# Prompt attention of a two-layer streaming encoder: value product with stationary values, flipped sign, deferred normalisation

## The chip, the core and the metric

One Trainium2 chip, of which one core runs the whole program. The metric is the device time of one execution in microseconds, the median of several runs. Engines are named as in the profile: PE multiplies matrices (PEld loads its weights), DVE is VectorE, ACT ScalarE, POOL GpSimd, SP issues DMAs.

## What is computed

An inference step of two layers: a gated recurrence with a feed-forward, then sparse attention with a feed-forward, for 1024 prompt frames and 8 running streams of 16 frames. The change touches the attention of the second layer. For each query frame an indexer has chosen keys; with the rest masked, attention is a softmax over the chosen keys. Per query head, cut from the reference:

```python
qg = qb.reshape(B, blk, N_KV_HEADS, N_GROUPS, HEAD_DIM)
logits = jnp.einsum('btkgd,btskd->btkgs', qg, kg, preferred_element_type=F32) * scale
logits = jnp.where(valid[:, :, None, None, :], logits, -jnp.inf)
p = jax.nn.softmax(logits, axis=-1).astype(vg.dtype)
o = jnp.einsum('btkgs,btskd->btkgd', p, vg)
```

There are 16 query heads and 4 key-value heads of 64 dimensions. All data are float32.

## The kernel before

The program runs its phases one after the other, with a barrier between them: recurrence, feed-forward, projections, `select_phase` (index scores and part of the choice of keys), `attend_prompt_phase`, `attend_sample_phase`, output projection, feed-forward, final norm. Inside a phase every engine has its own instruction stream, in the order in which the code issues it, and the streams meet at semaphores.

`attend_prompt_phase` walks over 64 blocks: 8 tiles of 128 query frames (t = 0 to 7) times 8 head pairs (j). Tile t sees (t+1) x 128 keys. A block has two halves, its two heads, on partitions 0 to 63 and 64 to 127 of queries and keys. A unit is one half of one block, numbered u = 2n + half. For each unit:

- PE, `scores` (L1620 to L1622): three single-pass products for each piece of up to 512 keys (queries and keys are split in a high and a low part), on 64 rows of the array, into one bank for each piece.
- DVE, L1747: adds the mask (bfloat16, {0, -1e30}), writes the masked scores `probs` and the maximum of each piece; L1752 merges two maxima, L1754 negates: `neg_max`, which counts `maxed`.
- ACT, L1695: exponential with that bias in place, with the sum `total`; counts `exped`.
- PE, `turn` (L1631): transposes the probabilities in groups of 128 keys into two banks; ACT, L1688, copies them to `probs_t`, one copy a bank.
- PE, `values` (L1643): for each group of 128 keys the turned probabilities are the weights (128 x 128) and the values move (64 columns); a float32 product is two instructions. Query frames come out on the partitions.
- DVE, `invert` (L1737): reciprocal of the sum. ACT, L1702: copies the product to `o`, scaled by it. After both halves PE turns `o` (L1649), and ACT copies it to `o_t` (L1668).

DVE has a second task in between: `take_top` issues the remaining steps of the choice of keys for later tiles and for the sample streams (L1341 MAX and L1339 replace, in turn). A table `steps_by` says how many steps stand behind each unit's mask step; it weighs tile t by t + 3.

The order on PE, of the loop over n, is for each half: turn(n-1), scores(n), in the first half the output turn of n-2, values(n-1). On ACT for each half: copy(n-1), exponential(n), output copy of n-2 (first half), scaled copy (n-1). `scores(n, half)` waits for `maxed` of the same half of n-1, `turn` for `exped` and for the copy before, `values` for its own copy.

`attend_sample_phase` does the like in 16 units over 2176 keys; there DVE's L1938 takes the maxima of five chunks, a reduction joins them (L1941) and L1943 negates.

## Time and profile before

| | us |
|---|---|
| median of 3 runs | 4241.05 |
| lowest and highest | 4238.36, 4254.41 |
| span of the profiled execution | 4256.5 |
| of it prompt attention, from its first score product | 648.6 |

The page gives for each engine the busy time and its share of the span, and in 40 slices the busy tenths, with the clock that was granted to PE in tenths of full speed (2.4 GHz). A line of windows gives a stretch (from:to in us from the span's start, and its length), then busy us and number of instructions of PE, PEld, DVE, ACT and POOL, then the granted clock, the share of the DMA engines and GB/s. Groups give busy us, mean ns of one instruction, idle time ahead of them and what ended it. A timeline gives start, duration, engine, line, what is written from what, and how many instructions were merged in the row.

### The profile page before, as it was taken

The page shows a single profiled execution, that of the slowest core. Times are in us where ns is not written, and L with a number is a line of the kernel's source. Part 1 is how long each engine was busy: PE and PEld are TensorE (multiplying, and loading weights), DVE is VectorE, ACT ScalarE, POOL GpSimd, SP SyncE. Part 2 cuts the span into 40 slices and gives each one's busy share as a digit, 9 for nine tenths or more (in the row PEclk, how much of TensorE's full clock was granted, in tenths as well). Part 3 has the DMA queues.
Part 4 walks back from the last instruction along what each step waited for, and adds up shares of the span by engine and source line. Part 5 has one row for each costly group of instructions (what it writes and reads, how often), then busy time and mean ns, then how long its engine had stood idle before and what let it go on. Part 6 is the DMA issues. An engine that isn't in the chain of part 4 may idle for free. (4 is left out here: it accounts for less than half of the span.)

```text
span 4256.5 us, 57639 instructions
## 1 busy us (share of the span) xinstructions
PE 3965.5 (93%) x20761; PEld 3571.6 (84%) x20777; DVE 2283.6 (54%) x3818; ACT 1126.7 (26%) x2017; POOL 220.7 (5%) x300
## 2 busy tenths in 40 slices
PE   6999999987999999979978899999888899999998
PEld 5988888876999999969963678888447799999997
DVE  5455555545444444454477888877223444444445
ACT  4322222213111111122133433333332311112111
POOL 2000000003000000020000000000000200000000
PEclk8888888869999999999958555555999999999999
DMA  2111011001111111111212000000431011111111
GB/s 85 36 36 36 32 36 37 31 11 42 40 45 36 50 40 40 42 42 66 74 44 84 16 6 6 1 1 1 175 148 40 27 40 45 45 36 46 40 45 57
DMA packets 58083, 187.32 MB, mean 44 GB/s; under 512 B 6960, under 2 KB 23344, under 8 KB 53488
## 3 DMA queue, kind: packets, MB, share of 16 engines
q1 hardware_dynamic: 53184, 165.22, 11.2%
q0 software_dynamic: 4656, 18.65, 1.4%
q8 instruction: 178, 2.92, 0.3%
q14 instruction: 65, 0.53, 0.0%
HBM read 164.28 MB, written 19.57 MB: 43 GB/s over the span
## 5 line engine op out<-in xcount | busy, mean ns | idle before, releaser
L205 PE MATMUL ff0lin<-ff0h_hi,ff0w_hi 128*128 128x384 f32 x1056 | 356.1, 337 | 23.7 <-POOL ff0h_lo L163 15.4
L205 PE MATMUL ff1lin<-ff1h_hi,ff1w_hi 128*128 128x384 f32 x1056 | 356.7, 338 | 21.7 <-POOL ff1h_lo L163 13.8
L206 PE MATMUL ff1lin<-ff1h_lo,ff1w_hi 128*128 128x384 f32 x1056 | 356.1, 337 | 0.0
L207 PE MATMUL ff1lin<-ff1h_hi,ff1w_lo 128*128 128x384 f32 x1056 | 355.6, 337 | 0.0
L206 PE MATMUL ff0lin<-ff0h_lo,ff0w_hi 128*128 128x384 f32 x1056 | 355.2, 336 | 0.0
L207 PE MATMUL ff0lin<-ff0h_hi,ff0w_lo 128*128 128x384 f32 x1056 | 354.8, 336 | 0.0
L1643 PEld LDWEIGHTS ap_bank<-at_v,ap_probs_t 128*128 128x128 f32 x1152 | 258.6, 331 | 36.4 <-ACT ap_probs_t L1688 20.4
L205 PE MATMUL hg_lin<-hg_h_hi,hg_w_hi 128*128 128x384 f32 x768 | 271.1, 353 | 16.1 <-POOL hg_h_lo L163 14.2
L1643 PE MATMUL ap_bank<-at_v,ap_probs_t 128*128 128x64 f32 x1152 | 269.1, 418 | 10.2 <-ACT ap_probs_t L1688 10.1
L206 PE MATMUL hg_lin<-hg_h_lo,hg_w_hi 128*128 128x384 f32 x768 | 265.0, 345 | 0.0
L207 PE MATMUL hg_lin<-hg_h_hi,hg_w_lo 128*128 128x384 f32 x768 | 264.4, 344 | 0.0
L205 PEld LDWEIGHTS ff0lin<-ff0h_hi,ff0w_hi 128*128 128x128 f32 x1056 | 199.9, 189 | 26.1 <-POOL ff0h_lo L163 16.0
L205 PEld LDWEIGHTS ff1lin<-ff1h_hi,ff1w_hi 128*128 128x128 f32 x1056 | 200.6, 190 | 24.2 <-POOL ff1h_lo L163 14.4
L207 PEld LDWEIGHTS ff1lin<-ff1h_hi,ff1w_lo 128*128 128x128 f32 x1056 | 200.7, 190 | 0.0
L206 PEld LDWEIGHTS ff1lin<-ff1h_lo,ff1w_hi 128*128 128x128 f32 x1056 | 200.6, 190 | 0.0
L206 PEld LDWEIGHTS ff0lin<-ff0h_lo,ff0w_hi 128*128 128x128 f32 x1056 | 200.1, 190 | 0.0
L207 PEld LDWEIGHTS ff0lin<-ff0h_hi,ff0w_lo 128*128 128x128 f32 x1056 | 200.1, 189 | 0.0
L970 DVE TENSOR_TENSOR x<-x,ff1lin 128x384 f32<-128x384 f32 x264 | 141.2, 553 | 101.8 <-PE ff1lin L207 99.4
L970 DVE TENSOR_TENSOR x<-x,ff0lin 128x384 f32<-128x384 f32 x264 | 141.1, 553 | 101.8 <-PE ff0lin L207 99.4
L1695 ACT ACTIVATE ap_probs<-ap_probs,ap_neg_max 128x128 f32<-128x128 f32 (+7 forms) x128 | 99.2, 775 | 323.4 <-DVE ap_neg_max L1754 323.3
L205 PE MATMUL ff1lin<-ff1y_hi,ff1w_hi 128*128 128x384 f32 x528 | 180.0, 341 | 2.5 <-DVE ff1w_lo L199 2.5
L205 PE MATMUL ff0lin<-ff0y_hi,ff0w_hi 128*128 128x384 f32 x528 | 180.0, 341 | 2.5 <-DVE ff0w_lo L199 2.5
(328 smaller groups left out, 8767.4 us busy)
## 6 DMA issues: line engine op xcount, KB each, us to landing
ff0raw<-in_weights SPq DMA_DIRECT2D x66, 512.0 KB, 3.3
ff1raw<-in_weights SPq DMA_DIRECT2D x66, 512.0 KB, 3.2
...
```

The lines of the kernel that those rows point to most:

```text
L205: pe.matmul(out, w_hi, x_hi, start=start, stop=False)
L206: pe.matmul(out, w_hi, x_lo, start=False, stop=False)
L207: return pe.matmul(out, w_lo, x_hi, start=False, stop=stop)
L970: dve.tensor_tensor(xs, xs, lin[n % 6][:, 0:GT], ALU.add).then_inc(down_out, 1)
L1643: i = pe.matmul(ob[half][:, 0:HEAD_D], probs_t[:, half, c * P:(c + 1) * P], v_sb[:, c, col:col + HEAD_D], start=c == 0, stop=c == t)
L1695: act.activation(probs[:, half, 0:keys], probs[:, half, 0:keys], ACT.Exp, bias=neg_max[:, half], accum_out=total[:, half]).then_inc(exped, 1)
```

## The change

In prompt attention:

- The stored queries are scaled by the negative of the old scale, the mask is {0, +2^100}, DVE keeps the least value instead of the largest, and the exponential has scale -1 and that least value as its bias. No negation is left.
- The two pieces of a half lie side by side in one tensor of two banks, so that DVE's mask step, ACT's copy and the turns' target are one instruction or tensor over up to 1024 columns. `probs` has a second buffer for each half.
- In the value product the values are the weights (128 x 64), the turned probabilities move (128 columns), and the halves come out on partitions 0 to 63 and 64 to 127 of one bank: the output is already turned. Both halves are issued at the block's end, group by group in turn. ACT copies the bank to `o_t`, not yet normalised.
- The sums of four blocks are kept; one reciprocal of 128 x 8 serves them, `spread_inv` (eight products with the identity) lays the inverses out along the output's layout, and DVE's `normalize` multiplies four blocks of `o_t` at once.
- In the loop over n, PE now issues scores(n) ahead of turn(n-1) in each half, and values(n-1) after both halves; ACT issues exponential(n) ahead of copy(n-1).

In sample attention the maximum becomes a minimum and the negation falls away. Shapes, tiles and the selection steps are unchanged.

```diff
@@ -49,7 +49,7 @@
-NEG = -1e30
+OFF = 2.0 ** 100
...
@@ -1205,11 +1205,11 @@
-                    copy_rows(m * 2 + (Q_SLAB + par), m * 2 + (FIRST_Q + par), 1 - par, HEAD_D ** -0.5)
+                    copy_rows(m * 2 + (Q_SLAB + par), m * 2 + (FIRST_Q + par), 1 - par, -HEAD_D ** -0.5)
...
@@ -1344,7 +1344,7 @@
-    return dve.tensor_scalar(mask, score, TAKEN * 0.7, NEG, ALU.is_gt, ALU.mult)
+    return dve.tensor_scalar(mask, score, TAKEN * 0.7, OFF, ALU.is_gt, ALU.mult)
...
@@ -1556,14 +1556,14 @@
-    probs, probs_t = take("ap_probs", [P, 2, T_PROMPT]), take("ap_probs_t", [P, 2, T_PROMPT])
+    probs, probs_t = take("ap_probs", [P, 2, 2, T_PROMPT]), take("ap_probs_t", [P, 2, T_PROMPT])
-    part_max, neg_max = take("ap_part_max", [P, 2, 2]), take("ap_neg_max", [P, 2, 1])
-    total, inv = take("ap_total", [P, 2, 1]), take("ap_inv", [P, 2, 2, 1])
-    o = take("ap_o", [P, P])
+    least = take("ap_least", [P, 2, 2, 1])
+    total, inv = take("ap_total", [P, 2, GROUP, 2]), take("ap_inv", [P, 2, GROUP, 2])
+    GROUPS = len(blocks) // GROUP
...
-        bank = [ctx.enter_context(nc.psum_tensor(f"ap_bank{n}", [P, BANK], F32)) for n in range(8)]
-        qk, tr, ob = (bank[0:2], bank[2:4]), bank[4:6], bank[6:8]
+        qk = [ctx.enter_context(nc.psum_tensor(f"ap_qk{n}", [P, 2 * BANK], F32)) for n in range(2)]
+        tr = ctx.enter_context(nc.psum_tensor("ap_tr", [P, 2 * BANK], F32))
+        ob = ctx.enter_context(nc.psum_tensor("ap_ob", [P, BANK], F32))
+        inv_rows = ctx.enter_context(nc.psum_tensor("ap_inv_rows", [P, BANK], F32))
...
@@ -1611,12 +1612,12 @@
             def scores(n, half):
...
-                    pe.wait_ge(maxed, 2 * n + half - 1)
-                for c, (a, e) in enumerate(pieces((t + 1) * P)):
-                    out, keys = qk[half][c][:, 0:e - a], (rows, j // GROUP, slice(a, e))
+                    pe.wait_ge(masked, 2 * n + half - 1)
+                for a, e in pieces((t + 1) * P):
+                    out, keys = qk[half][:, a:e], (rows, j // GROUP, slice(a, e))
...
@@ -1628,44 +1629,50 @@
...
-                    i = pe.transpose(tr[c // 4][:, c % 4 * P:(c % 4 + 1) * P], probs[:, half, c * P:(c + 1) * P], const["ident"][:, :])
+                    i = pe.transpose(tr[:, c * P:(c + 1) * P], probs[:, half, n % 2, c * P:(c + 1) * P], const["ident"][:, :])
...
-            def values(n, half):
+            def values(n):
                 t, j = blocks[n]
-                pe.wait_ge(turned_out, 2 * n + half + 1)
+                pe.wait_ge(turned_out, 2 * n + 2)
                 if n:
-                    pe.wait_ge(o_out, 2 * n + half - 1)
-                    if half:
-                        pe.wait_ge(o_copied, n)
-                col = (j // GROUP * 2 + half) * HEAD_D
+                    pe.wait_ge(o_out, n)
                 for c in range(t + 1):
-                    i = pe.matmul(ob[half][:, 0:HEAD_D], probs_t[:, half, c * P:(c + 1) * P], v_sb[:, c, col:col + HEAD_D],
-                                  start=c == 0, stop=c == t)
+                    for half in range(2):
+                        rows, col = slice(half * HEAD_D, (half + 1) * HEAD_D), (j // GROUP * 2 + half) * HEAD_D
+                        i = pe.matmul(ob[rows, n % 2 * P:(n % 2 + 1) * P], v_sb[:, c, col:col + HEAD_D],
+                                      probs_t[:, half, c * P:(c + 1) * P], start=c == 0, stop=c == t)
...
-            def turn_o(n):
-                pe.wait_ge(o_out, 2 * n + 2)
-                pe.transpose(ob[1][:, P:2 * P], o[:, :], const["ident"][:, :]).then_inc(o_turned, 1)
+            def spread_inv(g):
+                pe.wait_ge(inv_set, g + 1)
+                if g:
+                    pe.wait_ge(normed, g)
+                for j in range(GROUP):
+                    for half in range(2):
+                        rows = slice(half * HEAD_D, (half + 1) * HEAD_D)
+                        i = pe.matmul(inv_rows[rows, j * P:(j + 1) * P], spread(inv[:, g % 2, j, half:half + 1], [P, HEAD_D]),
+                                      const["ident"][:, :], start=True, stop=True)
+                i.then_inc(inv_turned, 1)
...
             for n in range(len(blocks) + 1):
                 for half in range(2):
+                    if n < len(blocks):
+                        scores(n, half)
                     if n:
                         turn(n - 1, half)
-                    if n < len(blocks):
-                        scores(n, half)
-                    if n > 1 and half == 0:
-                        turn_o(n - 2)
-                    if n:
-                        values(n - 1, half)
-            turn_o(len(blocks) - 1)
+                if n:
+                    values(n - 1)
+                if n > GROUP and n % GROUP == 1:
+                    spread_inv(n // GROUP - 1)
+            spread_inv(GROUPS - 1)
...
             def copy_out(n):
...
-                act.wait_ge(o_turned, n + 1)
-                act.activation(o_t[:, j, t * P:(t + 1) * P], ob[1][:, P:2 * P], ACT.Copy).then_inc(o_copied, 1)
+                act.wait_ge(pv_done, n + 1)
+                act.activation(o_t[:, j, t * P:(t + 1) * P], ob[:, n % 2 * P:(n % 2 + 1) * P], ACT.Copy).then_inc(o_out, 1)
...
@@ -1679,28 +1686,22 @@
...
+                    if n < len(blocks):
+                        keys, u, g = (blocks[n][0] + 1) * P, 2 * n + half, n // GROUP
+                        act.wait_ge(masked, u + 1)
+                        if n % GROUP == 0 and half == 0 and g >= 2:
+                            act.wait_ge(inv_set, g - 1)
+                        act.activation(probs[:, half, n % 2, 0:keys], probs[:, half, n % 2, 0:keys], ACT.Exp,
+                                       bias=least[:, half, n % 2], scale=-1.0,
+                                       accum_out=total[:, g % 2, n % GROUP, half:half + 1]).then_inc(exped, 1)
                     if n:
-                        t = blocks[n - 1][0]
+                        keys = (blocks[n - 1][0] + 1) * P
...
-                            act.wait_ge(pv_done, 2 * (n - 1) + half - 1)
-                        for c, (a, e) in enumerate(pieces((t + 1) * P)):
-                            i = act.activation(probs_t[:, half, a:e], tr[c][:, 0:e - a], ACT.Copy)
-                        i.then_inc(turned_out, 1)
-                    if n < len(blocks):
-                        keys = (blocks[n][0] + 1) * P
-                        act.wait_ge(maxed, 2 * n + half + 1)
-                        if n:
-                            act.wait_ge(inv_set, 2 * n + half - 1)
-                        act.activation(probs[:, half, 0:keys], probs[:, half, 0:keys], ACT.Exp, bias=neg_max[:, half],
-                                       accum_out=total[:, half]).then_inc(exped, 1)
+                            act.wait_ge(pv_done, n - 1)
+                        act.activation(probs_t[:, half, 0:keys], tr[:, 0:keys], ACT.Copy).then_inc(turned_out, 1)
...
-                    if n:
-                        act.wait_ge(pv_done, 2 * (n - 1) + half + 1)
-                        act.wait_ge(inv_set, 2 * (n - 1) + half + 1)
-                        act.activation(o[:, half * HEAD_D:(half + 1) * HEAD_D], ob[half][:, 0:HEAD_D], ACT.Copy,
-                                       scale=inv[:, (n - 1) % 2, half]).then_inc(o_out, 1)
...
@@ -1729,33 +1730,36 @@
...
-            def invert(u):
-                n, half = divmod(u, 2)
-                dve.wait_ge(exped, u + 1)
-                if n > 1:
-                    dve.wait_ge(o_out, u - 3)
-                dve.reciprocal(inv[:, n % 2, half], total[:, half]).then_inc(inv_set, 1)
+            def invert(g):
+                dve.wait_ge(exped, 2 * GROUP * (g + 1))
+                if g >= 2:
+                    dve.wait_ge(inv_turned, g - 1)
+                dve.reciprocal(inv[:, g % 2], total[:, g % 2]).then_inc(inv_set, 1)
+
+            def normalize(g):
+                t, p = divmod(g, 2)
+                dve.wait_ge(inv_turned, g + 1)
+                dve.wait_ge(o_out, GROUP * (g + 1))
+                part = o_t[:, GROUP * p:GROUP * (p + 1), t * P:(t + 1) * P]
+                dve.tensor_tensor(part, part, inv_rows[:, :].rearrange("p (j t) -> p j t", t=P), ALU.mult).then_inc(normed, 1)
...
             for n, (t, j) in enumerate(blocks):
+                keys = (t + 1) * P
...
-                    if n:
-                        dve.wait_ge(turned, u - 1)
-                    parts = pieces((t + 1) * P)
-                    for c, (a, e) in enumerate(parts):
-                        dve.tensor_tensor_reduce(out=probs[:, half, a:e], in0=qk[half][c][:, 0:e - a],
-                                                 in1=mask_p[:, mask_at(t) + a:mask_at(t) + e], scale=1.0, scalar=-3e38,
-                                                 op0=ALU.add, op1=ALU.max, accum_out=part_max[:, half, c:c + 1])
-                    dve.drain()
-                    if len(parts) == 2:
-                        dve.tensor_tensor(part_max[:, half, 0:1], part_max[:, half, 0:1], part_max[:, half, 1:2], ALU.max)
-                        dve.drain()
-                    dve.tensor_scalar(neg_max[:, half], part_max[:, half, 0:1], -1.0, None, ALU.mult).then_inc(maxed, 1)
-                    if u:
-                        invert(u - 1)
+                    if n > 1:
+                        dve.wait_ge(turned, u - 3)
+                    dve.tensor_tensor_reduce(out=probs[:, half, n % 2, 0:keys], in0=qk[half][:, 0:keys],
+                                             in1=mask_p[:, mask_at(t):mask_at(t + 1)], scale=1.0, scalar=3e38,
+                                             op0=ALU.add, op1=ALU.min, accum_out=least[:, half, n % 2]).then_inc(masked, 1)
                     take_top(steps_by[u - 1] if u else first_steps, steps_by[u])
-            invert(2 * len(blocks) - 1)
+                if n >= GROUP and n % GROUP == 0:
+                    invert(n // GROUP - 1)
+                if n >= GROUP and n % GROUP == 2:
+                    normalize(n // GROUP - 1)
+            invert(GROUPS - 1)
+            normalize(GROUPS - 1)
...
@@ -1935,12 +1939,10 @@
...
-                    dve.tensor_scalar(probs[:, p, a:e], qk[c][:, 0:e - a], 0.0, None, ALU.add, ALU.max,
-                                      accum_out=part_max[:, p, c:c + 1]).then_inc(read, 1)
+                    dve.tensor_scalar(probs[:, p, a:e], qk[c][:, 0:e - a], 0.0, None, ALU.add, ALU.min,
+                                      accum_out=part_min[:, p, c:c + 1]).then_inc(read, 1)
                 dve.drain()
-                dve.reduce_max(neg_max[:, p], part_max[:, p, :], AX.X)
-                dve.drain()
-                dve.tensor_scalar(neg_max[:, p], neg_max[:, p], -1.0, None, ALU.mult).then_inc(maxed, 1)
+                dve.tensor_reduce(least[:, p], part_min[:, p, :], AX.X, ALU.min).then_inc(maxed, 1)
...
```

How the instructions stand on PE in the last tile, from the end of one half's scores to the start of the next. `ap_bank0` and `1` are the scores of half 0, `2` and `3` of half 1, `4` and `5` hold turned probabilities, `6` and `7` outputs. Before:

```order
L1622 MATMUL ap_bank1<-ap_k_lo_11833,ap_q_hi_11830 128x512
L1649 MATMUL ap_bank7<-c_ident_50,ap_o_11838 128x128 [waits ap_o_out]
L1643 MATMUL ap_bank6<-at_v_8863,ap_probs_t_11828 128x64 [waits ap_o_out,ap_turned_out]
L1643 MATMUL ap_bank6<-at_v_8863,ap_probs_t_11828 128x64 x7
L1631 MATMUL ap_bank4<-c_ident_50,ap_probs_11827 128x128 [waits ap_turned_out,ap_exped]
L1631 MATMUL ap_bank4<-c_ident_50,ap_probs_11827 128x128 x3
L1631 MATMUL ap_bank5<-c_ident_50,ap_probs_11827 128x128 x4
L1620 MATMUL ap_bank2<-ap_k_hi_11832,ap_q_hi_11830 128x512 [waits ap_maxed]
```

and now, at the end of a block (`ap_qk0`, `ap_qk1` are the scores of the halves, `ap_tr` the turned probabilities, `ap_ob` the output):

```order
L1623 MATMUL ap_qk1<-ap_k_lo_11833,ap_q_hi_11830 128x512
L1632 MATMUL ap_tr<-c_ident_50,ap_probs_11827 128x128 [waits ap_turned_out,ap_exped]
L1632 MATMUL ap_tr<-c_ident_50,ap_probs_11827 128x128 x7
L1643 MATMUL ap_ob<-ap_probs_t_11828,at_v_8863 64x128 [waits ap_o_out,ap_turned_out]
L1643 MATMUL ap_ob<-ap_probs_t_11828,at_v_8863 64x128 x15
L1621 MATMUL ap_qk0<-ap_k_hi_11832,ap_q_hi_11830 128x512 [waits ap_masked]
L1622 MATMUL ap_qk0<-ap_k_hi_11832,ap_q_lo_11831 128x512
```

Values of half 0 stood between the two halves' scores; now the values of both halves, sixteen products, stand behind the second turn and ahead of the next block's first scores, and wait once.

On ACT in the last tile before:

```order
L1688 ACTIVATE ap_probs_t_11828<-ap_bank5 128x512
L1695 ACTIVATE ap_probs_11827,ap_total_11836<-ap_probs_11827,ap_neg_max_11835 128x1024 [waits ap_inv_set,ap_maxed]
L1668 ACTIVATE o_t_10614<-ap_bank7 128x128 [waits ap_o_turned]
L1702 ACTIVATE ap_o_11838<-ap_bank6,ap_inv_11837 128x64 [waits ap_inv_set,ap_pv_done]
L1688 ACTIVATE ap_probs_t_11828<-ap_bank4 128x512 [waits ap_pv_done,ap_turned]
L1688 ACTIVATE ap_probs_t_11828<-ap_bank5 128x512
L1695 ACTIVATE ap_probs_11827,ap_total_11836<-ap_probs_11827,ap_neg_max_11835 128x1024 [waits ap_inv_set,ap_maxed]
L1702 ACTIVATE ap_o_11838<-ap_bank7,ap_inv_11837 128x64 [waits ap_inv_set,ap_pv_done]
```

and now:

```order
L1694 ACTIVATE ap_probs_11827,ap_total_11835<-ap_probs_11827,ap_least_11834 128x1024 [waits ap_inv_set,ap_masked]
L1702 ACTIVATE ap_probs_t_11828<-ap_tr 128x1024 [waits ap_pv_done,ap_turned]
L1675 ACTIVATE o_t_10614<-ap_ob 128x128 [waits ap_pv_done]
L1694 ACTIVATE ap_probs_11827,ap_total_11835<-ap_probs_11827,ap_least_11834 128x1024 [waits ap_masked]
L1702 ACTIVATE ap_probs_t_11828<-ap_tr 128x1024 [waits ap_pv_done,ap_turned]
L1694 ACTIVATE ap_probs_11827,ap_total_11835<-ap_probs_11827,ap_least_11834 128x1024 [waits ap_masked]
```

The copy of the turned probabilities (L1688, now L1702) stood ahead of the other block's exponential (L1695, now L1694) and now stands behind it; the two scaled copies are gone.

## Rows read from the trace of the kernel before

**Rows 1.** The page, parts 1 and 2: engines' busy shares; granted clock in 40 slices.

```profile
PE 3965.5 (93%) x20761; PEld 3571.6 (84%) x20777; DVE 2283.6 (54%) x3818; ACT 1126.7 (26%) x2017; POOL 220.7 (5%) x300
...
PEclk8888888869999999999958555555999999999999
```

**Rows 2.** Windows, one a query tile: us; PE, PEld, DVE, ACT, POOL busy (x); clock; DMA; GB/s.

```profile
2329.30:2360.40 31.10, 25.90 (x97) 20.18 (x97) 20.40 (x85) 14.45 (x64) 2.35 (x1) 0.50 0.12 35
2360.40:2406.80 46.40, 39.68 (x148) 29.78 (x147) 41.50 (x121) 19.41 (x74) 2.35 (x1) 0.50 0.04 12
2406.80:2464.20 57.40, 54.90 (x196) 41.61 (x195) 51.90 (x135) 23.04 (x74) 2.35 (x1) 0.50 0.04 10
2464.20:2533.90 69.70, 69.51 (x244) 51.82 (x243) 60.39 (x130) 28.59 (x76) 2.36 (x1) 0.50 0.03 8
2533.90:2621.80 87.90, 87.90 (x341) 75.94 (x340) 74.27 (x185) 32.09 (x87) 2.36 (x1) 0.50 0.02 7
2621.80:2721.60 99.80, 99.80 (x389) 86.16 (x388) 83.64 (x187) 37.10 (x89) 2.36 (x1) 0.50 0.00 1
2721.60:2836.70 115.10, 115.10 (x437) 98.07 (x436) 89.59 (x155) 40.68 (x89) 2.35 (x1) 0.50 0.00 1
2836.70:2977.90 141.20, 138.14 (x526) 115.16 (x525) 102.85 (x164) 46.55 (x96) 0.00 (x0) 0.51 0.00 1
sum 648.60, PE 630.93 PEld 518.71 DVE 524.54 ACT 241.91 POOL 16.49; mean PE 78.87 PEld 64.84 DVE 65.57 ACT 30.24 POOL 2.06
```

**Rows 3.** Groups of instructions by line and shape, 2325 to 2979 us: busy, mean ns, idle before.

```profile
L1643 PE MATMUL ap_bank<-at_v,ap_probs_t 128*128 128x64 f32 x1152 | 269.1, 418 | 10.2 <-ACT ap_probs_t L1688 10.1
...
L1747 DVE CUSTOM_DVE_ANT_0 ap_probs<-ap_bank,mask_p 128x512 f32<-128x512 f32 x96 | 65.1, 690 | 79.1 <-PE ap_bank L1622 75.8 <-issue 3.3
...
L1688 ACT ACTIVATE ap_probs_t<-ap_bank 128x512 f32<-128x512 f32 x96 | 55.5, 595 | 64.0 <-PE ap_bank L1631 63.8
...
L1737 DVE RECIPROCAL ap_inv<-ap_total 128x1 f32<-128x1 f32 x128 | 20.9, 164 | 2.0 <-issue 1.9
L1754 DVE TENSOR_SCALAR ap_neg_max<-ap_part_max 128x1 f32<-128x1 f32 x128 | 19.7, 154 | 9.9
...
L1695 ACT ACTIVATE ap_probs<-ap_probs,ap_neg_max 128x1024 f32<-128x1024 f32 x16 | 18.4, 1148 | 57.5 <-DVE ap_neg_max L1754 57.5
```

**Rows 4.** Timeline in query tile 7: start, duration, engine, line, count.

```profile
2936.11 0.63 PE L1621 MATMUL ap_bank<-ap_k_hi,ap_q_lo 64*128 64x512 f32 x1
...
2936.53 0.62 PE L1622 MATMUL ap_bank<-ap_k_lo,ap_q_hi 64*128 64x512 f32 x1
...
2937.09 3.59 PEld L1643 LDWEIGHTS ap_bank<-at_v,ap_probs_t 128*128 128x128 f32 x16
2937.19 0.69 DVE L1747 CUSTOM_DVE_ANT_0 ap_probs<-ap_bank,mask_p 128x512 f32<-128x512 f32 x1 [1.27 <-PE ap_bank L1622]
```

**Rows 5.** Windows, the MAX steps alone (L1341), first and last query tile.

```profile
2329.30:2360.40 31.10, 5.10 (x7) 0.50 0.12 35
...
2836.70:2977.90 141.20, 36.67 (x16) 0.51 0.00 1
```

**Rows 6.** Windows, the replace steps alone (L1339), first and last query tile.

```profile
2329.30:2360.40 31.10, 7.20 (x16) 0.50 0.12 35
...
2836.70:2977.90 141.20, 37.94 (x32) 0.51 0.00 1
```

**Rows 7.** Timeline of sample attention at 2.4 GHz: scores on 64 x 64 tiles; values.

```profile
3102.36 1.08 PE L1847 MATMUL as_bank<-as_keys,as_q_u 64*64 64x512 f32 x4
...
3107.21 3.81 PE L1868 MATMUL as_bank<-as_vals,as_probs_t 128*128 128x128 f32 x32 [0.69 <-ACT as_probs_t L1913]
```

**Rows 8.** Windows: the scoring of select_phase for the prompt, and sample attention.

```profile
2150.00:2250.00 100.00, 90.46 (x252) 66.20 (x254) 86.77 (x166) 42.31 (x86) 0.00 (x0) 0.50 0.12 44
...
3000.00:3220.00 220.00, 185.51 (x1148) 109.92 (x1163) 64.67 (x239) 74.79 (x109) 3.07 (x13) 0.98 0.33 129
```

**Rows 9.** PE timeline at the end of prompt attention: sixteen value instructions.

```profile
2968.36 2.00 PE L1643 MATMUL ap_bank<-at_v,ap_probs_t 128*128 128x64 f32 x16 [0.96 <-ACT ap_probs_t L1688]
```

21 lines of the change are left out of this document (10 added, 11 removed).

## The prediction

> **What bounds the kernel now.** The change lies almost wholly in prompt attention. The page comes first: PE is busy 93% of the span, and its granted clock, near full speed in most slices, falls to 5 tenths in seven slices [rows 1]. Six of them in a row are prompt attention. The windows, cut at the first product of each query tile t = 0 to 7, say the same: eight windows, 648.6 us together (with the phase's tail in the last), clock 0.50, which is the lower of TensorE's two levels, 1.2 GHz [rows 2]. There one sees two engines near the end of their time: from t = 3 on PE is busy 98 to 100%, and DVE is busy 90% in t = 1 and 2 and 73 to 87% later [rows 2]. So the phase is bound by PE, with DVE close behind.
>
> What PE does, in one block (one of 8 head pairs of a tile; k = t+1 groups of 128 keys; all at 1.2 GHz): the timeline of t = 7 shows score products of 512 columns 0.42 us apart, and sixteen value instructions in 3.59 us, 0.21 us each [rows 4]. A float32 value product is two instructions (1152 for 576 products [rows 3]), so a group of 128 keys costs 0.427 us a half and 0.853 a block. They move 64 columns only; the turns, which move 128, are spaced by the same 0.21, so what sets 0.21 is the load of 128 weight columns.
>
> **What the change does to single costs.** (1) *Values*: weights of 64 columns, 128 moving, the two halves on two column tiles of the array. Sample attention's values move 128 columns an instruction, 32 in 3.81 us at 2.4 GHz, 0.11 each without the last one's run-out [rows 7], so 0.213 at 1.2 GHz; one half after the other would cost 0.853 a group as before. The trace has no two column tiles side by side; the nearest row is four 512-column instructions on two 64 x 64 tiles: 1.08 us, where one after the other needs 4 x 4 x 0.107 = 1.7 [rows 7]. I take side by side, 0.427 a group and block, and keep 0.853 as the other end. Over 288 groups (8 blocks, sum of k = 36) that takes 123 us off PE's own work.
> The Trainium skill (TensorEngine Tiling (Array Packing), Key Properties) says that tiles load and multiply in parallel; by its rule the first end holds. The same section says that a change of tiling mode drains TensorE, which speaks against this change: it has one switch more a block (scores, turn, scores, turn, values). The trace agrees on the size: 2937.09 - 2936.53 - 0.427 = 0.13 us at such a switch [rows 4], 8 us in 64 blocks, which the sum below has.
> (2) *DVE*: the negation (154 ns x 128) and 112 of 128 reciprocals (164 ns) go [rows 3], and with them the merge of two maxima and a second read-out for t of 4 and more (64 each, taken as 0.16 and 0.08 us): 54 us of busy time. Sixteen normalisations of 128 x 512 come, at the 690 ns of a mask step of that size [rows 3]: 11 us.
> (3) *ACT*: loses two scalings and one copy's wait a block; it is busy 242 of 648.6 us [rows 2], so nothing.
> (4) *PE, small things*: 64 output turns go; sixteen spreads of the inverse come, 8 products on column tiles, 16 instructions, 8 x 0.213 + 0.1 = 1.8 us each, 29 us in all, standing between values and the next scores. One after the other it would be 3.5 each.
> (5) *The mask constant and the sign* cost nothing: same instructions, same sizes. *Sample attention* loses a 154 ns DVE step between maxima and exponential in 16 units; PE works on values meanwhile, so 0 to 4 us, taken 1.
>
> If PE and DVE only had to fit their work, t = 1 to 5 would fall to DVE's time and the phase to some 553 us (rival C). But the order of the work changes, and that is where I choose.
>
> **The new ring.** On ACT the exponential of block n now stands ahead of the copy of block n-1, and on PE the scores ahead of the turn, with both halves' values at the block's end. Write M(n,h) for DVE's mask step of block n, half h. From M(n,1) the path runs: exponential(n,1); then, since ACT is in order, copy(n-1,1); then values(n-1), which wait for that copy; then scores(n+1,0), which stand behind values on PE; then M(n+1,0). Before, values(n-1,h) waited for a copy that stood ahead of exponential(n,h), so no such path existed. DVE meanwhile has only the selection steps of one half to do. Its length, by k and S (S = scores of one half: 3 x 0.213 us for a piece of up to 256 keys, 3 x 0.32 for 384, 3 x 0.427 for 512; so 0.64, 0.64, 0.96, 1.28, 1.92, 1.92, 2.24, 2.56 for t = 0 to 7):
> - mask step to exponential 0.133k + 0.20 (690 ns at 512 keys [rows 3], plus read-out and handover);
> - exponential 0.107k + 0.29 (1148 ns at 1024 keys, 187 ns of accumulator read-out partly behind it [rows 3]);
> - copy 0.107k + 0.22 (595 ns at 512 [rows 3]);
> - values 0.427k + 0.15; scores S + 0.13; end of scores to mask step 0.24 (2937.19 - 2936.53 - 0.427 [rows 4]).
> Sum: 0.774k + S + 1.23.
> The other half, from M(n+1,0) to M(n+1,1), is DVE's: 0.133k + 0.17, the selection steps of one half, and 0.25 of handover. The steps are the two groups' busy time over 16 halves: t = 0: 12.3/16 = 0.77; t = 7: 74.6/16 = 4.66 [rows 5, 6]; between them, by the same windows, 1.96, 2.49, 2.83, 3.38, 3.77, 4.08.
> For t = 7: 9.98 + 1.23 + 4.66 + 0.25 = 16.1 us a block, 129 a tile. All eight: 31.7, 48.6, 62.6, 75.1, 91.9, 102.2, 114.6, 129.0; sum 655.7. With the spreads 29, and 4 for the last block's values, spread and normalisation, **689 us at 1.2 GHz against 648.6 [rows 2]: 40 slower**. Tile by tile the phase before took 31.1, 46.4, 57.4, 69.7, 87.8, 99.8, 115.1 [rows 2]: the new ring loses 1 to 5 us a tile before the spreads, so 123 us of saved PE time comes back as idle time on PE and DVE.
>
> **The clock.** At 2.4 GHz the ring is shorter by 0.213k + S/2 a block, 110 us in all, and by 14 on the spreads and 2 at the end: 563, that is 86 faster than before. So the level decides. What the rows show: prompt scoring, PE 90% busy with products on 64 rows of the array, stays at 0.50; sample attention, PE busy 84% but with full-height values and pairs of 64-row tiles, has 0.98 [rows 8]. Prompt attention before is 64-row scores, turns, and values that move data half the time, and has 0.50, yet at its very end, right behind a run of values and turns, it rises for a moment: sixteen value instructions take 2.00 us [rows 9] in place of 3.59 [rows 4]. The change makes the values a dense, full-height stretch (0.427k: 2.1 to 3.4 us for t = 4 to 7), but ahead of it PE now idles some 3 to 4 us a block and behind it come 64-row scores. I expect short rises that begin in or behind the values from t = 4 on and fall away in the idle time. They then speed the scores behind them: 8 x (0.96 + 0.96 + 1.12 + 1.28) = 35 us if every block has one; two thirds of that, 23, is my value. Ends: 0 and 126.
>
> **Sum.** 689 - 23 = 666 for the phase, 17 slower; with 1 off sample attention +16 on the median of 4241.05: **4257 us**. The profiled execution has a span of 4256.5, 15 above the median; its differences are used on the median, its own time after would be about 4272.
>
> **Rivals.**
> A. *The forecast*, short rises: 4240 to 4280, since the two thirds may be a third or all, with the values themselves partly at the higher level. 62% (of it 43 within 0.5%, 19 above).
> B. *No rise at all*, as before: 4241 + 40 = 4281, up to 4290 where handovers are larger. 13%. For it: 0.50 in all eight windows [rows 2], and more idle time than before.
> C. *The higher level through most of the phase*, or *the ring does not bind* (an engine handles the steps sooner than I read) and DVE's work sets the time: 4241 - 86 = 4155 by the first; by the second DVE's busy 524.5 [rows 2] less 43, plus 32 for 128 handovers and some 40 in the tiles where PE needs as much, 553, so 4145; in part, up to 4220. 17%. For it: 0.98 in sample attention with its idle time [rows 8]. Against: there the work per us is denser than in this ring.
> The Trainium skill (TensorEngine Tiling (Array Packing), When to Use Tiling) recommends just this swap with two column tiles for a moving side of 64; its gain shows in full only in case C.
> D. *The column tiles run one after the other*: 0.427 us more a group, 123 us on the ring, and 27 on the spreads: 689 + 150 = 839 at 1.2 GHz, 4431. But then the dense stretches are twice as long and the clock rises sooner; halfway to the 638 of 2.4 GHz (563 + 75) it is 739, 4331. 8%. Decides if the two halves' instructions start over 0.2 us apart.
>
> **How the numbers follow.** Within 0.5% (21 us, about what a measurement can tell here): 43%. Slower by more: 19 + 13 + 8 = 40%. Faster by more: 17%. The range leaves out D and most of C: 4190 to 4300.
>
> **What would show it.** Values: pairs of instructions a few ns apart, sixteen pairs in 3.4 us at t = 7. The ring: in the chain and the waits, PE values waiting for ACT's copy several us a block, DVE's mask step of half 0 waiting for scores while half 1's does not, PE busy down to some 75 to 80% in late tiles; windows near 49, 63, 75 us for t = 1 to 3 with the clock at 0.50. The clock: 0.55 to 0.75 in t = 4 to 7. It is wrong if DVE hardly waits, if the clock is 0.9 or over, or if the values take over 6 us a block.

## The result and the profile after

| | before | after |
|---|---|---|
| median of 5 runs | 4250.59 | 4279.56 |
| lowest and highest | 4238.36, 4259.27 | 4271.11, 4281.09 |
| span of the profiled execution | 4256.5 | 4279.5 |
| of it prompt attention | 648.6 | 677.2 |

The ratio is 1.006, 95% interval 1.0044 to 1.0075: the change makes the kernel 19 to 32 us slower. Forecast were 4257 us, or 16 us slower, in a range of 4190 to 4300. The profiled spans differ by 23.0 us: prompt attention takes 28.6 more, what stands behind it (sample attention among it) 3.2 less, and it starts 2.4 earlier.

The page answers to [rows 1]: PE's busy share falls from 93 to 89%, and three of the slices of prompt attention show a clock of 6 tenths.

```profile
PE 3799.6 (89%) x20953; PEld 3406.4 (80%) x20969; DVE 2246.8 (53%) x3386; ACT 1082.3 (25%) x1825; POOL 220.6 (5%) x300
...
PEclk8888888879999999999958555666999999999999
```

The windows, cut in the same manner as [rows 2] (us; PE, PEld, DVE, ACT, POOL busy; clock; DMA; GB/s):

```profile
2326.90:2361.60 34.70, 24.80 (x107) 17.08 (x107) 18.91 (x59) 12.02 (x53) 2.36 (x1) 0.50 0.11 31
2361.60:2412.90 51.30, 35.30 (x173) 23.81 (x171) 39.01 (x91) 15.99 (x57) 2.36 (x1) 0.53 0.04 11
2412.90:2478.40 65.50, 45.35 (x221) 31.17 (x219) 49.77 (x106) 19.41 (x57) 2.36 (x1) 0.55 0.03 9
2478.40:2553.30 74.90, 60.27 (x269) 39.77 (x267) 58.03 (x99) 22.83 (x57) 2.36 (x1) 0.50 0.03 8
2553.30:2650.60 97.30, 69.11 (x365) 55.43 (x363) 67.53 (x108) 26.24 (x57) 2.35 (x1) 0.57 0.02 6
2650.60:2755.80 105.20, 73.98 (x413) 59.62 (x411) 76.57 (x110) 29.65 (x57) 2.34 (x1) 0.60 0.00 1
2755.80:2871.50 115.70, 74.26 (x460) 59.88 (x458) 83.50 (x78) 33.07 (x57) 2.35 (x1) 0.68 0.00 0
2871.50:3004.10 132.60, 87.76 (x572) 69.73 (x570) 97.41 (x89) 38.02 (x60) 0.00 (x0) 0.71 0.00 1
sum 677.20, PE 470.83 PEld 356.48 DVE 490.73 ACT 197.23 POOL 16.47; mean PE 58.85 PEld 44.56 DVE 61.34 ACT 24.65 POOL 2.06
```

PE's busy time falls by 160 us, DVE's by 34, and yet every window but the last is longer than before. From t = 1 on PE is busy only 64 to 80% of a window, and DVE 69 to 77%: no engine is busy all the time, so the bound is a path that runs from one to the next. Here are two groups of 2325 to 3000 us (busy, mean ns, idle ahead) and two waits in the window of t = 6 (total, times, longest); they name the path:

```profile
L1643 PE MATMUL ap_ob<-ap_probs_t,at_v 128*64 128x128 f32 x1120 | 135.6, 425 | 182.6 <-ACT ap_probs_t L1702 182.6
...
L1654 PE MATMUL ap_inv_rows<-c_ident,ap_inv 128*64 128x128 f32 x240 | 27.0, 400 | 0.0
```

```profile
PE ap_ob L1643 <- ACT ap_probs_t L1702: 35.9, 8, 5.0
DVE ap_probs L1753 <- PE ap_qk L1623: 28.6, 8, 5.6
```

PE idles 183 us in front of the values, always for ACT's copy; before, the same place cost 10 [rows 3]. The spreads (L1654) are 27 us of work that stands right behind the values. One block of t = 7 in the timeline, all at 1.2 GHz, shows the whole ring (mask step of half 1, exponential, copy, values, scores, mask step of half 0):

```profile
2976.08 3.68 PE L1643 MATMUL ap_ob<-ap_probs_t,at_v 128*64 128x128 f32 x32 [4.92 <-ACT ap_probs_t L1702]
...
2979.69 0.79 PE L1621 MATMUL ap_qk<-ap_k_hi,ap_q_hi 64*128 64x512 f32 x1
...
2982.66 1.23 DVE L1753 CUSTOM_DVE_ANT_0 ap_probs<-ap_qk,mask_p 128x1024 f32<-128x1024 f32 x1 [3.32 <-PE ap_qk L1623]
...
2988.74 1.23 DVE L1753 CUSTOM_DVE_ANT_0 ap_probs<-ap_qk,mask_p 128x1024 f32<-128x1024 f32 x1 [0.18 <-issue]
...
2990.01 1.15 ACT L1694 ACTIVATE ap_probs<-ap_probs,ap_least 128x1024 f32<-128x1024 f32 x1 [3.77 <-DVE ap_least L1753]
...
2991.15 1.00 ACT L1702 ACTIVATE ap_probs_t<-ap_tr 128x1024 f32<-128x1024 f32 x1
...
2992.21 3.61 PE L1643 MATMUL ap_ob<-ap_probs_t,at_v 128*64 128x128 f32 x32 [2.94 <-ACT ap_probs_t L1702]
```

From start to start: values to scores 3.61 us, scores to the mask step of half 0 2.97, from there to that of half 1 6.08 (DVE's own: mask step and selection steps), to the exponential 1.27, to the copy 1.14, to the next values 1.06. The prediction had 3.57, 2.93, 6.14, 1.26, 1.15 and 1.08, together 16.1; the trace gives 16.13. The mask step of half 1 waits for nothing but its engine, that of half 0 waits for its scores.

One link is not alike in all tiles. In t = 4 DVE's stretch from the mask step of half 0 to that of half 1 takes 5.57 us in six of the eight blocks, where the prediction's mean over the halves gives 4.47; the first row is half 0, the second half 1:

```profile
2576.66 0.83 DVE L1753 CUSTOM_DVE_ANT_0 ap_probs<-ap_qk,mask_p 128x640 f32<-128x640 f32 x1 [4.99 <-PE ap_qk L1623]
...
2582.23 0.82 DVE L1753 CUSTOM_DVE_ANT_0 ap_probs<-ap_qk,mask_p 128x640 f32<-128x640 f32 x1 [0.18 <-issue]
```

Of the selection steps of t = 4, 33 us stand between the halves' mask steps, on the ring, and 21 behind the second, where DVE would wait anyway; the prediction put 27 on the ring. In t = 3 it is the other way: 20 and 28, for 23.

The clock rises behind the values in some blocks. Here the values begin at 1.2 GHz, end at 2.4, and the scores behind them run 0.23 to 0.33 us apart in place of 0.43 to 0.60, so the mask step starts 1.69 us behind the first score product and not 2.97:

```profile
2944.99 3.34 PE L1643 MATMUL ap_ob<-ap_probs_t,at_v 128*64 128x128 f32 x32 [2.94 <-ACT ap_probs_t L1702]
...
2948.26 0.49 PE L1621 MATMUL ap_qk<-ap_k_hi,ap_q_hi 64*128 64x512 f32 x1
...
2948.59 0.39 PE L1622 MATMUL ap_qk<-ap_k_hi,ap_q_lo 64*128 64x512 f32 x1
...
2949.95 1.23 DVE L1753 CUSTOM_DVE_ANT_0 ap_probs<-ap_qk,mask_p 128x1024 f32<-128x1024 f32 x1 [2.18 <-PE ap_qk L1623]
```

### The profile page after: what moved, and what is told of

Read it like the earlier page. It is cut to its first block and busy times, and to the rows that moved or that the text cites. A ratio compares the mean times of both kernels' runs of the same rounds, so it can differ in the third digit from the quotient of the medians.

```text
span 4279.5 us, 56800 instructions
## 1 busy us (share of the span) xinstructions
PE 3799.6 (89%) x20953; PEld 3406.4 (80%) x20969; DVE 2246.8 (53%) x3386; ACT 1082.3 (25%) x1825; POOL 220.6 (5%) x300
## 3 DMA queue, kind: packets, MB, share of 16 engines
q8 instruction: 179, 2.93, 0.3%
## 5 line engine op out<-in xcount | busy, mean ns | idle before, releaser
L1643 PE MATMUL ap_ob<-ap_probs_t,at_v 128*64 128x128 f32 x1152 | 137.5, 421 | 183.7 <-ACT ap_probs_t L1702 183.7
L1643 PEld LDWEIGHTS ap_ob<-ap_probs_t,at_v 128*64 128x64 f32 x1152 | 112.4, 222 | 205.2 <-ACT ap_probs_t L1702 205.2
L205 PEld LDWEIGHTS ff1lin<-ff1h_hi,ff1w_hi 128*128 128x128 f32 x1056 | 199.9, 189 | 26.8 <-POOL ff1h_lo L163 16.1
L1694 ACT ACTIVATE ap_probs<-ap_probs,ap_least 128x128 f32<-128x128 f32 (+7 forms) x128 | 99.2, 775 | 472.7 <-DVE ap_least L1753 472.7
L1753 DVE CUSTOM_DVE_ANT_0 ap_probs<-ap_qk,mask_p 128x128 f32<-128x128 f32 (+7 forms) x128 | 96.9, 758 | 170.4 <-PE ap_qk L1623 159.9
```

The costliest lines, as they stand in the source:

```text
L205: pe.matmul(out, w_hi, x_hi, start=start, stop=False)
L1643: i = pe.matmul(ob[rows, n % 2 * P:(n % 2 + 1) * P], v_sb[:, c, col:col + HEAD_D], probs_t[:, half, c * P:(c + 1) * P], start=c == 0, stop ...
L1694: act.activation(probs[:, half, n % 2, 0:keys], probs[:, half, n % 2, 0:keys], ACT.Exp, bias=least[:, half, n % 2], scale=-1.0, accum_out= ...
L1753: dve.tensor_tensor_reduce(out=probs[:, half, n % 2, 0:keys], in0=qk[half][:, 0:keys], in1=mask_p[:, mask_at(t):mask_at(t + 1)], scale=1.0 ...
```

## The experiments

Times are in us. Medians are of the runs of each kernel, beside runs of the kernel before on the same chip (4247 to 4251 us). "Phase" is the sum of the eight windows.

### The ring: one exchange on ACT

```diff
+                    if n:
+                        keys = (blocks[n - 1][0] + 1) * P
...
+                        act.activation(probs_t[:, half, 0:keys], tr[:, 0:keys], ACT.Copy).then_inc(turned_out, 1)
                     if n < len(blocks):
...
-                    if n:
-                        keys = (blocks[n - 1][0] + 1) * P
...
-                        act.activation(probs_t[:, half, 0:keys], tr[:, 0:keys], ACT.Copy).then_inc(turned_out, 1)
```

> The changed kernel with one exchange on ACT: in each half the copy of the turned probabilities of block n-1 stands ahead of the exponential of block n. Ring theory: the path mask step, exponential, copy, values, scores, mask step is cut, since values no longer wait for an exponential of the next block; what is left is PE's and DVE's own work, some 580 us of phase at 1.2 GHz in place of the 677 measured, so about 4180 us. Rival (the phase is long for another reason: the spreads, the two column tiles, DVE's total work): 4270 to 4285, as the changed kernel.

Measured: 4140.43 us, ratio 0.9741 (0.970 to 0.978), 139 us less than the changed kernel and also faster than the kernel before. The phase falls from 677.2 to 537.0:

```profile
2357.90:2400.40 42.50, 35.01 (x172) 23.68 (x170) 38.95 (x91) 17.26 (x59) 2.37 (x1) 0.54 0.04 13
2400.40:2452.00 51.60, 44.67 (x221) 30.57 (x219) 48.33 (x102) 19.97 (x57) 2.37 (x1) 0.57 0.04 11
...
2668.80:2756.90 88.10, 60.72 (x460) 48.90 (x458) 83.59 (x79) 33.67 (x57) 2.40 (x1) 0.83 0.00 1
...
sum 537.00, PE 425.27 PEld 319.70 DVE 488.83 ACT 203.11 POOL 16.60; mean PE 53.16 PEld 39.96 DVE 61.10 ACT 25.39 POOL 2.08
```

In t = 1 and 2 the clock is what it was with the ring (0.54 and 0.57 beside 0.53 and 0.55), and 51.3 and 65.5 us become 42.5 and 51.6; that gain is the order's. In the late tiles the clock goes up too, to 0.83 in t = 6. My figure of 580 us held the clock at 1.2 GHz; the 43 us below it I put down to the rise, which no run separates. The ring theory stands. The rival, that spreads, column tiles or total work make the phase long, is out as the main cause; what the spreads add is measured below.

### The ring, seen from DVE: all selection steps behind one half

```diff
+    steps_by = [steps_by[u + (u % 2 == 0)] for u in range(len(steps_by))]
```

> The changed kernel, with the selection steps of each block all issued behind DVE's mask step of half 0 and none behind that of half 1; their number in each block is as before. Ring theory: DVE waits anyway between the mask step of half 1 and the next one of half 0, so steps taken from there save nothing, and each step added behind half 0 lengthens the block. By the prediction's numbers that is the steps of one half, 8 x (0.77 + 1.96 + 2.49 + 2.83 + 3.38 + 3.77 + 4.08 + 4.66) = 190 us: about 4470. Rival (only DVE's or PE's total work counts, in whatever order): 4270 to 4290.

Measured: 4474.85 us (one run), phase 868.3, 191.1 more than the changed kernel's 677.2 where 190 were expected:

```profile
sum 868.30, PE 476.22 PEld 360.50 DVE 493.34 ACT 197.08 POOL 16.45; mean PE 59.53 PEld 45.06 DVE 61.67 ACT 24.63 POOL 2.06
```

The engines' busy sums are those of the changed kernel within 6 us. The same work in another place costs 191 us, which no theory of total work explains.

### Order and products apart

In the kernel before, the order of the changed one alone (PE: scores, turn, then both halves' values; ACT: exponential, copy; two buffers of probabilities). PE's part of the edit:

```diff
                 for half in range(2):
+                    if n < len(blocks):
+                        scores(n, half)
                     if n:
                         turn(n - 1, half)
-                    if n < len(blocks):
-                        scores(n, half)
                     if n > 1 and half == 0:
                         turn_o(n - 2)
+                for half in range(2):
                     if n:
                         values(n - 1, half)
```

> The kernel before, with the order of the changed one alone: PE issues scores(n) ahead of turn(n-1) and both halves' values at the block's end, ACT the exponential of n ahead of the copy of n-1, two buffers of probabilities. Values, signs, reciprocals and scaling are as before. Ring theory: the order alone makes the ring, and here with values of 0.853 us a group in it in place of 0.427: 689 us less 29 for the spreads, plus 123, so about 780, less some clock; 4340 to 4375. Rival (the loss comes from the new value product or the spreads, the order is neutral): 4235 to 4260.

Measured: 4336.69, ratio 1.0211 (1.019 to 1.0232), phase 727.9:

```profile
sum 727.90, PE 633.74 PEld 525.91 DVE 525.29 ACT 235.06 POOL 16.52; mean PE 79.22 PEld 65.74 DVE 65.66 ACT 29.38 POOL 2.06
```

The order alone costs 79 us of phase, somewhat less than expected. Values of half 0 wait for their own copy here, and run in PE's wait for the other, so only half 1's 0.427 us a group are in the ring, not 0.853. By the prediction's prices that is 656 without spreads, and 4 at the end. Measured are 68 more, and the trace shows most of them on DVE's links: in t = 6 one block (mask steps of half 0 at 2815.91 and 2832.04) takes 16.13 us for 14.3, of it 1.15 more between the halves' mask steps (6.58 for 5.43) and 0.55 more from the second of them to the exponential (1.68 for 1.13), where the second mask piece, the merge and the negation stand. Of the 1.15, 0.5 is the unequal share of selection steps, which the changed kernel has too (5.95 there).

Both orders of a half set back in the changed kernel, with its products kept: the exchange on ACT above, and on PE the one below. The values of both halves stay at the block's end, which is not the order of before.

```diff
                 for half in range(2):
-                    if n < len(blocks):
-                        scores(n, half)
                     if n:
                         turn(n - 1, half)
+                    if n < len(blocks):
+                        scores(n, half)
```

> As copy_first, and on PE the turn of block n-1 stands ahead of the scores of block n in each half (the order before the change). Ring theory: the copy's own wait for the turn shrinks too; about 28 us less than copy_first, 550 us of phase, about 4150 us. Rival (PE's order matters as much as ACT's because turns now wait for exponentials at the head of the queue): slower than copy_first by 10 or more.

Measured: 4134.20, ratio 0.9731 (0.9693 to 0.9769), phase 530.5. The further gain is 6 us of median, within the two intervals, and not 28: DVE is busy 95% in t = 6 (84.0 of 88.5 us), and PE has time left.

```profile
2664.30:2752.80 88.50, 64.37 (x461) 51.39 (x460) 83.99 (x79) 33.95 (x59) 2.36 (x1) 0.79 0.00 1
...
sum 530.50, PE 416.31 PEld 315.93 DVE 488.67 ACT 200.03 POOL 16.52; mean PE 52.04 PEld 39.49 DVE 61.08 ACT 25.00 POOL 2.06
```

Of the whole phase DVE waits 16 us for scores (160 in the changed kernel):

```profile
DVE ap_probs L1753 <- PE ap_qk L1623: 16.4, 18, 2.0
```

So the two parts stand against each other (phase):

| | turn and copy first | scores and exponential first |
|---|---|---|
| kernel before | 648.6 | 727.9 |
| changed kernel | 530.5 | 677.2 |

The rows differ in more than the value product: the 118 us of the first column are all of the change but the order of queues, the sign flip (14, below) and the deferred normalisation among it. The swap of the value product was not run by itself, so its own share is not shown. In the first column the values also stand differently, in each half before and at the block's end after.

PE's order set back alone (the exchange on PE without that on ACT):

> The changed kernel with PE's order alone set back: the turn of block n-1 ahead of the scores of block n. ACT keeps the exponential of n ahead of the copy of n-1. Ring theory: the ring runs over ACT's order (values wait for a copy that stands behind the next block's exponential), so it stays: 4265 to 4290. Rival (PE's order makes it): most of the 110 us that the exchange on ACT gave, 4170 or less.

Measured: 4400.79, ratio 1.0357 (1.0336 to 1.0378), phase 796.8. Both expectations missed. The timeline in t = 7 shows why:

```profile
2966.04 1.76 PE L1632 MATMUL ap_tr<-c_ident,ap_probs 128*128 128x128 f32 x7
...
2969.47 1.22 DVE L1753 CUSTOM_DVE_ANT_0 ap_probs<-ap_qk,mask_p 128x1024 f32<-128x1024 f32 x1 [6.36 <-PE ap_qk L1623]
...
2970.74 1.15 ACT L1694 ACTIVATE ap_probs<-ap_probs,ap_least 128x1024 f32<-128x1024 f32 x1 [7.93 <-DVE ap_least L1753]
...
2971.88 0.90 ACT L1702 ACTIVATE ap_probs_t<-ap_tr 128x896 f32<-128x896 f32 x1
...
2972.92 1.73 PE L1632 MATMUL ap_tr<-c_ident,ap_probs 128*128 128x128 f32 x7 [3.49 <-ACT ap_probs_t L1702]
...
2974.58 0.79 PE L1621 MATMUL ap_qk<-ap_k_hi,ap_q_hi 64*128 64x512 f32 x1
```

The turn of half 1 waits for the copy of half 0 (one `tr` serves both halves), that copy stands behind the exponential of the next block, and the scores of half 1 now stand behind that turn. So half 0 has the ring as well: mask step 2969.47, exponential 2970.74, copy 2971.88, turn 2972.92, scores 2974.58. By the prediction's prices the two halves in series are 1.334k + 2S + 2.44; over the eight tiles that gives 735, with 33 for spreads and the end 768. The path has one more piece: the turn of half 0 of the next block, which stands between the values and the next scores (2966.04, behind values that start at 2962.86). At 0.213k + 0.1 a block it adds 68, which makes 836 at 1.2 GHz. Measured are 796.8 with the clock at 0.50 to 0.65; that the clock gives back those 39 is not shown. In t = 1, at 0.50, this sum is 58.9 with the spreads and the window 61.4. The PE order of the change is no fault of its own, then: given ACT's new order it keeps the loss of phase at 29 us instead of 148.

### The terms of the sum

The sign flip alone, in the kernel before:

```diff
...
+                                                 op0=ALU.add, op1=ALU.min,
+                                                 accum_out=part_max[:, half, c:c + 1] if len(parts) == 2 else neg_max[:, half])
...
-                    dve.tensor_scalar(neg_max[:, half], part_max[:, half, 0:1], -1.0, None, ALU.mult).then_inc(maxed, 1)
```

> The kernel before with the sign flip alone, in prompt and sample attention: no negation on DVE, minimum in place of maximum, the exponential with scale -1. PE is busy 98 to 100% in prompt attention from t = 3 on, so DVE's saved 20 us of negations and their waits are off the path there: 0 to 6 us less, 4235 to 4250 against 4250. Rival (DVE is what really sets the phase before): 20 to 35 us less, 4215 to 4230.

Measured: 4235.86, ratio 0.9972 (0.9961 to 0.9983), 12 us less by the ratio, more than I expected and less than the rival.

```profile
2356.40:2398.80 42.40, 39.41 (x149) 29.78 (x148) 38.93 (x104) 20.46 (x76) 2.36 (x1) 0.50 0.05 13
...
2522.30:2610.10 87.80, 87.80 (x340) 75.85 (x339) 71.86 (x169) 32.81 (x87) 2.36 (x1) 0.50 0.02 7
...
2825.00:2961.20 136.20, 130.63 (x526) 109.05 (x525) 100.26 (x148) 45.93 (x96) 0.00 (x0) 0.55 0.00 1
sum 634.20, PE 622.09 PEld 512.34 DVE 502.30 ACT 244.33 POOL 16.52; mean PE 77.76 PEld 64.04 DVE 62.79 ACT 30.54 POOL 2.06
```

In t = 4 to 6, where PE is busy all the time, nothing changes (87.8 in t = 4; 87.9 before [rows 2]). In t = 0 to 2, where DVE was near its end, 8.7 us go, a quarter us a half in t = 1; and 5.0 in t = 7, with the clock at 0.55 in place of 0.51. DVE was a second bound in the early tiles.

The spreads, issued ahead of the values, in PE's wait:

```diff
+                if n > GROUP and n % GROUP == 1:
+                    spread_inv(n // GROUP - 1)
                 if n:
                     values(n - 1)
-                if n > GROUP and n % GROUP == 1:
-                    spread_inv(n // GROUP - 1)
```

> The changed kernel with the sixteen spreads of the inverses issued ahead of the values of the block, where PE waits for ACT's copy, in place of behind them. Ring theory with the spreads as one of its parts: they go off the path, 1.9 us each, 15 of 16 of them, so 25 to 29 us less than the changed kernel: 4250 to 4255. Rival (the spreads are hidden already, or only their clock effect counts): within 5 us of 4280.

Measured: 4256.59, ratio 1.0018 (1.0008 to 1.0027), phase 653.3, 23.9 less:

```profile
sum 653.30, PE 471.98 PEld 355.19 DVE 490.79 ACT 197.23 POOL 16.48; mean PE 59.00 PEld 44.40 DVE 61.35 ACT 24.65 POOL 2.06
```

The term of 29 us (27 for these fifteen) was right within what the clock can shift (0.65 in place of 0.71 in t = 7, 0.75 in place of 0.68 in t = 6), and one move of two lines takes them off the path.

The halves' values one after the other:

```diff
-                for c in range(t + 1):
-                    for half in range(2):
+                for half in range(2):
+                    for c in range(t + 1):
```

> The changed kernel, with all value products of half 0 issued ahead of all of half 1, so that neighbours in the queue use the same column tile. If the column tiles run side by side only when their instructions alternate: 0.427 us more for each group of 128 keys and block on the ring, up to 123 us at 1.2 GHz and about 90 with the clock rising behind the longer values: 4360 to 4400. If the alternation gives nothing: no change, 4270 to 4290.

Measured: 4326.54 (one run), phase 723.4, 46 more: between the two expectations, so both missed. At t = 7 the 32 instructions of a block take 5.42 us where alternating ones take 3.68 (above); the first row is the block, the second its first seven instructions, the third thirteen around the change from half 0 to half 1, the last two the end of another block:

```profile
3017.95 5.42 PE L1643 MATMUL ap_ob<-ap_probs_t,at_v 128*64 128x128 f32 x32 [4.15 <-ACT ap_probs_t L1702]
...
3017.95 1.75 PE L1643 MATMUL ap_ob<-ap_probs_t,at_v 128*64 128x128 f32 x7 [4.15 <-ACT ap_probs_t L1702]
...
3019.50 2.19 PE L1643 MATMUL ap_ob<-ap_probs_t,at_v 128*64 128x128 f32 x13
...
3005.42 0.27 PE L1643 MATMUL ap_ob<-ap_probs_t,at_v 128*64 128x128 f32 x1
...
3005.53 0.27 PE L1643 MATMUL ap_ob<-ap_probs_t,at_v 128*64 128x128 f32 x1
```

Within a half at 1.2 GHz six steps take 1.75 - 0.42 us, 0.21 to 0.22 each, one instruction lasting 0.42 (425 ns in the group above): so one after the other is 0.853 a group, as the prediction's other end had it. Two things soften it. Around the change of halves twelve steps take 2.19 - 0.42, 0.15 each: the last instructions of half 0 and the first of half 1 run side by side, without alternation in the queue. The granted clock was 0.50 there, so it isn't the clock. And at the end of the longer stretch the clock rises: 0.11 apart, 0.27 each. So a block costs 1.74 us more and not 3.4, and the mean clock of the last window is 0.76 in place of 0.71. The same edit in the kernel without the ring:

> copy_turn_first with all values of half 0 ahead of half 1's, the same edit that cost 47 us in the changed kernel. If DVE sets the time here, the longer values stand beside its steps: 0 to 10 more, 4134 to 4145. Rival (values on the path as before): 30 to 47 more, 4165 to 4180.

Measured: 4146.18, ratio 0.9756 (0.9736 to 0.9775), 12 more than copy_turn_first, phase 545.2 in place of 530.5. That is a little above the expected 0 to 10: a quarter to a third of the price remains where DVE is busy most of the time.

### The clock

Products whose result nobody reads, put in PE's gap ahead of the values:

```diff
+            def filler(n):
+                t, j = blocks[n]
+                if n:
+                    pe.wait_ge(o_out, n)
+                for c in range(4 + t):
+                    pe.matmul(ob[:, 2 * P:4 * P], k_hi[:, 0, 0:P], k_hi[:, 0, 0:2 * P], start=True, stop=True)
...
                 if n:
+                    filler(n - 1)
                     values(n - 1)
```

> The changed kernel with t + 4 additional full-height single-pass products of 256 columns (k_hi times k_hi, into an unused part of the output bank, never read) between the second turn and the values, where PE waits 3 to 5 us for the copy; they add work to PE and nothing to the result. Clock theory: the clock falls because PE idles there, and goes to 0.85 or more in the late tiles; scores and values speed up, phase 600 to 640 us, 4205 to 4245. Rival (the 64-row scores keep the clock down whatever stands in the gap): clock 0.50 to 0.70 as now, 4275 to 4300.

Measured: 4251.14, ratio 1.0004 (0.9989 to 1.0019), phase 645.2, 32 less with 39 us more of PE's work:

```profile
2479.30:2546.20 66.90, 53.77 (x323) 38.83 (x321) 57.09 (x99) 22.83 (x57) 2.38 (x1) 0.75 0.03 9
...
2848.20:2974.90 126.70, 96.62 (x670) 79.36 (x668) 97.42 (x89) 38.04 (x60) 0.00 (x0) 0.80 0.00 1
sum 645.20, PE 509.70 PEld 407.64 DVE 490.55 ACT 197.28 POOL 16.54; mean PE 63.71 PEld 50.96 DVE 61.32 ACT 24.66 POOL 2.07
```

```profile
2898.61 1.55 PE L1663 MATMUL ap_ob<-ap_k_hi 128*128 128x256 f32 x11
2903.78 3.68 PE L1643 MATMUL ap_ob<-ap_probs_t,at_v 128*64 128x128 f32 x32 [3.62 <-ACT ap_probs_t L1710]
...
2916.62 2.69 PE L1663 MATMUL ap_ob<-ap_k_hi 128*128 128x256 f32 x11
2919.91 1.97 PE L1643 MATMUL ap_ob<-ap_probs_t,at_v 128*64 128x128 f32 x32 [0.59 <-ACT ap_probs_t L1710]
```

Of two neighbouring blocks with eleven filler products each, the first runs them at 2.4 GHz in 1.55 us, PE then idles 3.62, and its values are back at 1.2 GHz (3.68). The second runs them in 2.69, PE idles 0.59, and its values take 1.97. So idle time in the gap does go with the lower clock, and filling it raises the mean from 0.71 to 0.80 in t = 7; a filler of fixed length defeats itself: at the higher clock it is over sooner and leaves the gap open. The result is between the two expectations, 0.75 to 0.80 and not full speed.

### A better version

both_first_spread is copy_turn_first with the spreads in front of the values; both_first_weights also gives tile 0 more selection steps:

```diff
-    weight = [t + 3 for t, _ in blocks]
+    weight = [max(t + 3, 4) for t, _ in blocks]
```

> copy_turn_first (4134 us) with the spreads of the inverses ahead of the block's values. There DVE is busy 93 to 96% from t = 3 on and PE has time left, so what was worth 24 us on the ring is worth 0 to 8 here: 4126 to 4136. Rival (PE's path still sets the end): 4105 to 4115.

> As both_first_spread, with the weight of query tile 0 in the table of selection steps raised from 3 to 4, since DVE is idle 11 of 28 us in that tile and hardly later. If DVE sets the time, some 8 us of steps move into the idle time: 4 to 8 less, about 4125. Rival (tile 0 gets longer by what it takes over): no change.

Measured: 4131.72, ratio 0.9725 (0.9707 to 0.9742), and 4130.53, ratio 0.9718 (0.9701 to 0.9735). The spreads are worth 2.5 us here, less than these runs can tell, where they were 24 on the ring. The weights gain nothing: tile 0 takes 32.4 us in place of 27.9 and the later ones give as much back.

Against the changed kernel the two versions are 148 and 149 us faster, by the order of two instructions in each half and a place for the spreads.

## Why the prediction was right, step by step

- **What bounds before.** Right in the main, incomplete in one point: PE in t = 3 to 6, but in t = 0 to 2 DVE took part, and flip_only found 9 us there and 5 in t = 7. The prediction named DVE "close behind" and priced nothing for it; in the changed kernel this doesn't enter, since the ring bounds every tile. The remark that the ring loses 1 to 5 us a tile is wrong for the last two: by its own numbers it is 114.6 for 115.1 in t = 6 and 129.0 for 141.2 in t = 7. DVE's busy time fell by 34 us where 43 were taken, which is off the path.
- **Values side by side, 0.427 us a group.** Right: 3.57 forecast and 3.61 measured in t = 7 at 1.2 GHz. The Trainium skill (TensorEngine Tiling (Array Packing), Key Properties) says that tiles work in parallel; the trace agrees, 3.68 us beside 5.42 in turn. The other end, 0.853, holds within a half only; with the overlap where the halves meet and the earlier rise, serial values cost 46 us of phase, where rival D had 123 at 1.2 GHz. D's halfway figure of 4331 is close to the 4326.54 of values_in_turn, but by luck: it had 27 for spreads in turn, which that run leaves side by side, and it did not know of the overlap where the halves meet. The 0.13 us at a change of tiling mode is a row's figure alone; the section named beside it in the prediction gives no size that a trace could agree with.
- **The ring.** Right in place, and in size on the whole. Six links of a block of t = 7 add up to 16.13 us for 16.1 forecast. Tile by tile, with 3.6 for two spreads in each and 4 at the end, the ring at 1.2 GHz was 35, 52, 66, 79, 96, 106, 118, 137 us; measured are 35, 51, 66, 75, 97, 105, 116, 133, with the clock above 0.50 in six of the eight. The one link that was mis-sized is DVE's, from the mask step of half 0 to that of half 1: the prediction spread the selection steps evenly over the halves, 257 us in 64 blocks, and the trace has 265, 4 less in t = 3 and 3 to 4 more in each of t = 4 to 6. copy_first takes the ring away and 139 us go; steps_first_half lengthens it by 190 forecast and 191 measured, in a single run and with a clock that was lower too (0.59 in place of 0.68 in t = 6), so the agreement within 1 us is partly luck.
- **The spreads, 29 us.** Right: 23.9 for 15 of the 16, whose busy time is 27.0.
- **The clock.** The kind was right (0.57, 0.60, 0.68, 0.71 in t = 4 to 7, rises that begin in or behind the values and go in the idle time), and so nearly was the size. Block by block, against the blocks of the same t at 1.2 GHz, the way from the first scores to the mask step is shorter by 17 us in all and that from values to scores by 3: 20, for 23 taken. It is not all of 677.2 against 689, which leaves 12: the other 8 went to DVE's link above. So the phase came out 11 longer than 666 by two small misses, 8 on DVE's link and 3 on the clock, with the rest within 1 or 2. That link also is why the window of t = 4 is 2 us longer than the ring at 1.2 GHz (95.5 with two spreads) though its clock is 0.57, and why that of t = 3 is 4 shorter (78.7) at 0.50.
- **Sample attention, 1 us.** All that stands behind prompt attention takes 3.2 less, within the 0 to 4; sample attention was not taken apart from it.
- **The rest of the miss** is the reference: five runs put the kernel before at 4250.59, not 4241.05. The change costs 29 us by the medians and 25 by the ratio, for 16 forecast: the sign and the mechanism were right, and the cost came out near the upper end of the forecast's own 4240 to 4280.

Rival B (no rise, 4281) is near the median in number, but its mechanism did not hold: the clock did rise. Rival C needed the clock at 0.9 or a ring that does not bind. It came true only where the ring was taken away: 530.5 us of phase in copy_turn_first, for 553 or 563 forecast for it. The Trainium skill (TensorEngine Tiling (Array Packing), When to Use Tiling) recommends this swap for a moving side of 64; there, with the other parts of the change, it is 118 us of phase.
